# A decoder trunk's mixers: value tiles, convolutions and poolings in a mixed order, and two pieces of work on other engines

**Profiler page.** One profiled execution on the slowest core, in us unless ns is written; L12 is line 12 of the kernel. 1 busy time (PEld: TensorE's weight loads), 2 busy tenths in 40 slices (PEclk: granted clock), 3 DMA queues, 4 the chain that ended last, 5 costly groups with the idle time before them and its releaser, 6 DMA issues.

```text
span 2629.5 us, 36557 instructions; the slowest of 8 cores (2619.5 to 2629.5 us)
## 1 busy us (share of the span) xinstructions
PE 2547.4 (97%) x12080; PEld 1175.1 (45%) x12320; DVE 1328.5 (51%) x2441; ACT 745.0 (28%) x1273; POOL 400.4 (15%) x673
## 2 busy tenths in 40 slices
PE   6999999999999999999999999999999999999996
PEld 3444444444444444444444444444444444444443
DVE  5775332226887523133687752313468774322347
ACT  5533201013553410101365341010235433011022
POOL 4410000001441000000144100000014310000001
PEclk9999999999999999999999999999999999999998
DMA  7633423124364342212446343320354542332212
GB/s 175 134 65 69 76 32 68 25 46 70 60 106 73 61 84 51 40 17 50 79 70 103 54 81 65 59 34 15 59 83 77 97 77 45 64 57 34 37 42 96
DMA packets 161783, 173.02 MB, mean 66 GB/s; under 512 B 125120, under 2 KB 127296, under 8 KB 161600
## 3 DMA queue, kind: packets, MB, share of 16 engines
q0 software_dynamic: 32960, 113.39, 25.8%
q1 hardware_dynamic: 128640, 57.28, 10.4%
HBM read 246.27 MB, written 8.39 MB: 97 GB/s over the span
## 4 chain that ended last, share of the span: by engine, by line
PE 90%; issue 3%; DVE 2%; DMA 2%; POOL 2%; ACT 1%; DVEq 0%; POOLq 0%; ACTq 0%; SPq 0%
PE P L673 45%; PE P L689 23%; PE P L502 11%; PE P L659 8%; PE P L517 2%; DMA XT<-XB 1%; POOL SM L532 1%; DMA W<-w_chunks 0%; ACT VN L545 0%; PE P L558 0%; POOL T L612 0%; DMA X<-x 0%; DMA W<-w_v 0%; POOL SM L531 0%; DVE X L474 0%
## 5 line engine op out<-in xcount | busy, mean ns | idle before, releaser
L673 PE MATMUL P<-XT,W 128*128 128x512 bf16 x5517 | 1212.8, 379 | 6.1
L673 PEld LDWEIGHTS P<-XT,W 128*128 128x128 bf16 x5632 | 551.0, 98 | 664.6
L678 DVE TENSOR_TENSOR BIG<-P,T 128x512 bf16<-128x512 f32 x352 | 242.8, 690 | 766.9 <-PE P L673 708.3
L677 ACT ACTIVATE T<-P 128x512 f32<-128x512 f32 x352 | 209.5, 595 | 1247.7 <-PE P L673 1247.6
L689 PE MATMUL P<-W,BIG 128*128 128x512 bf16 x2257 | 515.9, 379 | 2.5
L485 DVE SCALAR_TENSOR_TENSOR X<-X,P 128x512 f32<-128x512 f32 x512 | 347.9, 686 | 334.4 <-PE P L689 292.9
L502 PE MATMUL P<-XT,W 128*128 128x512 bf16 x1745 | 406.8, 385 | 26.9 <-DVE T L625 14.6
L689 PEld LDWEIGHTS P<-W,BIG 128*128 128x128 bf16 x2304 | 225.4, 98 | 271.9
L502 PEld LDWEIGHTS P<-XT,W 128*128 128x128 bf16 x1792 | 174.4, 99 | 236.0 <-issue 40.9
L659 PE MATMUL P<-W,BIG 128*128 128x512 bf16 x1003 | 222.4, 379 | 1.2 <-ACT T L573 0.2
L478 POOL TENSOR_TENSOR MVB<-MVB,CNH 128x1 f32<-128x1 f32 x128 | 85.9, 671 | 761.8 <-DVE MVB L476 460.4
(11 more groups left out here) (65 smaller groups left out, 1096.6 us busy)
## 6 DMA issues: line engine op xcount, KB each, us to landing
W<-w_gu_t POOLq DMA_DIRECT2D x88, 512.0 KB, 6.3
W<-w_chunks POOLq DMA_DIRECT2D x56, 512.0 KB, 7.0
W<-w_dn_t POOLq DMA_DIRECT2D x36, 512.0 KB, 5.6
X<-x SPq DMA_DIRECT2D x16, 512.0 KB, 7.8
W<-w_o_t POOLq DMA_DIRECT2D x16, 512.0 KB, 6.4
out<-X SPq DMA_DIRECT2D x16, 512.0 KB, 2.6
W<-w_v POOLq DMA_DIRECT2D x16, 384.0 KB, 8.3
GBUF<-ln_g SPq DMA_DIRECT2D x8, 512.0 KB, 5.9
```

Source lines behind the costliest of these rows:

```text
L673: r = e.matmul(o.handle[:], lhsT=wv[:, h, k, :], rhs=XT[:, k, n * 512:(n + 1) * 512], start=(k == 0), stop=(k == 7))
L677: S.add("act", lambda e: e.activation(out=t.handle[:, 0:512], in_=pg.handle[:], func=AF.Silu), reads=[pg], writes=[t], dur=0.6, table="silu")
L678: S.add("dve", lambda e: e.tensor_tensor(out=BIG[:, ml, n * 512:(n + 1) * 512], in0=pu.handle[:], in1=t.handle[:, 0:512], op=ALU.mult), re ...
```

**Timings so far.**

| | us |
|---|---|
| time, median of 3 runs (2626.42 to 2627.59) | 2626.9 |
| the profiled execution's own time | 2631.07 |
| its span on the slowest core | 2629.5 |
| TensorE matmul busy | 2547.4 |
| VectorE busy | 1328.5 |
| ScalarE busy | 745.0 |
| GpSimd busy | 400.4 |

**Reference program.**

```python
def reference(x, ...):
    for l in range(DEPTH):                                  # DEPTH = 4
        proj = x @ w_in[l]                                  # (8, 2048, 2432)
        xa, gb, gc, p, uv = ...                             # columns 384, 384, 384, 256, 768
        ya = short_gated_conv(xa, gb, gc, w_conv[l])        # gb * causal 3-tap conv of gc * xa
        yb = multiscale_pool(p, w_pool[l], pool_scale[l])   # trailing means of 2, 4, 8, 16 tokens
        yc = chunked_sgu(uv, sgu_ln_g[l], w_spatial[l], b_spatial[l])
        mix = jnp.concatenate([ya, yb, yc], axis=-1) @ w_o[l]
        h = layer_norm(ALPHA * x + mix, ln1_g[l], ln1_b[l])
        x = layer_norm(ALPHA * h + swiglu(h, w_gate_up[l], w_down[l]), ln2_g[l], ln2_b[l])
    return x

def chunked_sgu(uv, sgu_ln_g, w_spatial, b_spatial):
    uv = jax.nn.gelu(uv, approximate=False)
    u, v = uv[..., :384], uv[..., 384:]
    vh = _norm_stats(v.reshape(b, s, 6, 64))                # mean and variance of each 64 columns
    vh = vh * sgu_ln_g.reshape(6, 64)
    mixed = einsum('hts,bnshd->bnthd', masked w_spatial, vh in chunks of 128 tokens) + b_spatial
    return u * mixed
```

**Patch.** The list of the mixers is put in another order in seven of the eight halves (in the first half of layer 0, `pre`, only the convolutions are written out). The first addition of a pooling goes from GpSimd to VectorE. The normalisation of a value tile is done on ScalarE for all tiles, and no longer on VectorE for every second one (`NORM_DVE`). The PSUM banks of the convolution's gate (`gb`) and of the spatial product get a class of their own, "G", of at most four banks, beside "A" with six.

```diff
-NORM_DVE = (1,)
+NORM_DVE = ()
...
-        S.pool("PS", [ps(f"P{b}", [128, 512]) for b in range(8)], {"A": 6, "F": 4, "T": 2})
+        S.pool("PS", [ps(f"P{b}", [128, 512]) for b in range(8)], {"A": 6, "G": 4, "F": 4, "T": 2})
...
             def chunk_mm(c, n, hold=(), extra=()):
                 v, half = where[c]
-                o = S.vt("PS", "A")
+                o = S.vt("PS", "G" if c[0] == "gb" else "A")
...
             def sgu_out(j, n, vns, u):
-                m = S.vt("PS", "A")
+                m = S.vt("PS", "G")
...
             def pooled(c, n):
...
-                S.add("pool", lambda e: e.tensor_tensor(out=ta.handle[:, 1:528], in0=z.handle[:, 1:528], in1=z.handle[:, 0:527], op=ALU.add), reads=zr, writes=[ta], dur=1.3)
+                S.add("dve", lambda e: e.tensor_tensor(out=ta.handle[:, 1:528], in0=z.handle[:, 1:528], in1=z.handle[:, 0:527], op=ALU.add), reads=zr, writes=[ta], dur=0.71)
...
             g0, g1 = 2 * hf, 2 * hf + 1
             vns = {g0: [sgu_v(4 * g0 + t) for t in range(4)]}
-            pooled(0, g0)
-            pooled(0, g1)
-            vns[g1] = [sgu_v(4 * g1 + t) for t in range(4)]
-            pooled(1, g0)
-            pooled(1, g1)
-            for j in range(3):
-                conv(j, g0)
-                conv(j, g1)
+            if pre:
+                pooled(0, g0)
+                pooled(0, g1)
+                vns[g1] = [sgu_v(4 * g1 + t) for t in range(4)]
+                pooled(1, g0)
+                pooled(1, g1)
+                conv(0, g0)
+                conv(0, g1)
+                conv(1, g0)
+                conv(1, g1)
+            else:
+                conv(0, g0)
+                pooled(0, g0)
+                vns[g1] = [sgu_v(4 * g1 + t) for t in range(2)]
+                conv(0, g1)
+                vns[g1] += [sgu_v(4 * g1 + t) for t in range(2, 4)]
+                pooled(0, g1)
+                conv(1, g0)
+                pooled(1, g0)
+                conv(1, g1)
+                pooled(1, g1)
+            conv(2, g0)
+            conv(2, g1)
             for j in range(3):
                 u0 = sgu_u(j, g0)
                 u1 = sgu_u(j, g1)
```

**After the run.** The kernel now needs 0.56% less time.

The changed kernel takes 2612.1 us where the kernel before takes 2627.4 in the same comparison: a ratio of 0.9944, with a 95% interval of 0.9932 to 0.9956, or 15.3 us less.

The account below looks back on a forecast made before the run. TensorE was taken to bound the kernel where the change acts. Three stops and the clock's loss give 14 + 4 = 18 us; with part returning, 14 were taken: 2626.9 - 14 = 2613 us, range 2602 to 2631.

Parts of the forecast that it names:

- One wait recurs and will go: Poolings: a projection matmul waits for VectorE's first-token correction, 14.6 us in four times, about 4.7 in each of layers 1 to 3.
- The windows at the starts of layers 1 and 2: 60 us at the mixers' starts of layers 1 and 2: TensorE busy 54.65 and 55.07 us, VectorE 52.70 and 50.64.
- The clock's loss: Mixers' start of layer 1: granted clock 0.94 in the mean, 3.6 us of full-speed work lost; layer 2 at 1.00.
- A part returns as stops at other places: TensorE: some of the 18 us to be won comes back as stops elsewhere, so 14 us are taken.
- VectorE is relieved by 17.5 us: Whole run: 32 value tiles lose a subtraction and a product, 32 poolings gain an addition: 39.8 - 22.3 = 17.5 us.
- ScalarE gains 82 us, and that fits: Whole run: 32 times six normalisations of 0.427 us; about 10 us in the first window, where ScalarE was busy 33.65 of 60.
- The order spreads the same work: Mixers, every half but the first: convolutions between poolings and value tiles let the same VectorE work meet more TensorE work.
- The strongest way to the other side: Late ScalarE copies from PSUM: new 3 us stops in seven halves, old stops half removed, 2639 us; slower had chance 0.16.

**Why the prediction was right, and where its reasons were not.**

The forecast was 2613 us, faster; 2612.1 us were measured. Point by point:

- *One wait recurs and will go: a projection matmul stands about 4.7 us for VectorE's pooling step once in each of the layers 1 to 3.* Right. The wait (14.6 us in all, 13.9 of it in these layers) is gone after the change. In the 60 us that hold it in layer 1, TensorE is busy 59.75 us, where it had been busy 54.65.
- *The windows at the starts of layers 1 and 2 show it, with 54.65 and 55.07 us busy.* The second was misread: it begins behind that layer's stop, and its idle time comes mostly from a wait of 3.9 us for the transposed x on that core alone. Another core was busy 59.32 us in it. The forecast's 14 us do not rest on it, as they come from the list of waits.
- *The clock's loss is 3.6 us, behind one of the stops.* The mechanism was right, the size too small, since the second window missed its slow stretch and the third layer was not looked at. Behind each of the three stops sixteen matmuls took 6.37, 5.30 and 6.40 us instead of 3.62, 7.2 us in all (5.5 on core 0).
- *A part returns as stops at other places, 4 us.* Right in kind, too small: the waits that the layers 1 to 3 have after the change, mostly for ScalarE's copies out of PSUM, add up to 6.9 us. Short waits of 3.4 us for the convolution's gate product, which the forecast did not count, went in exchange. From core 0 before to core 2 after, TensorE's idle time there fell by 10.4 us (17.4 to 7.0) and its busy time by 3.1 (1910.5 to 1907.4), and the layers took 13.5 us less. Of the 5.5 us of slow matmuls on core 0, 2.4 are therefore not seen again as a gain; where they went was not found. That the forecast came within 1 us is in part luck: its misses on the clock, the new waits and the short waits nearly cancel.
- *VectorE is relieved by 17.5 us.* Its busy time fell by 27.1 (1328.5 to 1301.4). By lines the moves account for about 18 of that, as reckoned; the rest is other VectorE operations, four of which got shorter by 10.9 us (last section) while some grew by about 1.
- *ScalarE gains 82 us, and that fits.* Its busy time grew by 59.6 (745.0 to 804.6). The normalisations themselves grew by 65.2 (66.9 to 132.1), as the six of a tile overlap: they take about 2.1 us together, not six times 0.427. The rest overlaps with other operations of ScalarE. It fits, though most of the 6.9 us above are waits for ScalarE.
- *The order spreads the same work, and the relief of VectorE helps beside it.* This step failed. The forecast let the two add up, and when the order alone was to be run, 2613 to 2617 us were expected of it. With the order alone the kernel took 2640.5 us, 12.5 us more than the kernel before on the same chip; with the order and the PSUM class but no moves 2619.1; with the moves and the class in the old order 2645.9; with the order and the moves but no class 2618.5; with all three 2612.1.
- *The strongest way to the other side, ScalarE copying projections out late: 2639 us.* A loss of that size came, but in the old order, with the moves and the class (2645.9 us), and not by that way alone. The waits in the layers 1 to 3 add up to 24.5 us there (core 2), none over 2.5: 11.4 of them are for ScalarE, and 1.9 for its copies of projections; the others are for VectorE and for value weights.

**The main cause.** In the layers 1 to 3 the new order and the normalisation on ScalarE together take away a stop of TensorE of 4.6 to 4.7 us a layer, 13.9 us, and half-speed matmuls behind it; with what goes and comes beside it, these layers take 1914.8 us instead of 1928.2 (medians of the eight cores). The old stop comes from poolings whose buffers VectorE frees late. The new order ends that one, but without the moves a stop of 4.48 us comes elsewhere in each layer (a pooling's projection waiting for VectorE's last step): with the order and the class the three layers take 1925.9 us. With the normalisation moved as well, that stop is gone and they take 1918.5; with the addition moved too, 1914.8. In the old order the moves and the class end the stop as well, but the waits that come instead cost more (1940.8).

**The class** counts where the moves are missing: with the order alone the layers take 1945.2 us, with the order and the class 1925.9. With the moves they take 1916.0 without it, only 1.2 us more than with it, and the cores' ranges and the ratios' intervals overlap, so that a gain by the class in the whole change is not shown. The times by layer are read from one trace of each kernel.

**Why the order alone loses** is known by the waits and only in part by the cause. TensorE's idle time in the layers 1 to 3 rose from 17.4 to 30.1 us and its busy time by 3.5 (1910.5 to 1913.9), which is all of the 16.1 us lost there (core 0 before, core 2 with the order alone). Of the waits, 12.1 us are for the transposed x, 4.5 for the statistics of a value tile, 4.5 for poolings and 7.1 before the output projection. One was followed back: ScalarE stood 5.17 us in front of a cast of the layer norm's output, with a value tile's Gelu behind it in its queue, and TensorE then stopped 4.56 us. What makes the others was not shown.

Open too is layer 0: it takes 213.0 us with the order and the class but without the moves, 217.1 in the whole change and 225.7 with the addition on GpSimd (medians of cores that differ by 5 to 7 us), though its first half is listed nearly alike in all. If the moves could be left out of layer 0 alone, about 217.1 - 213.0 = 4.1 us, an estimate from these rows, would be there to win; that was not tried.

**What to carry to other kernels.**

Where a scheduler lays out several in-order queues ahead of time, the parts of a change are not terms of a sum: an order that is right for one division of work among the engines (2612.1 us) loses with another (2640.5), and the reverse (2645.9). Price a change of order together with the load on each engine, and ask of each stop not only whether it goes but which queue will be the next to hold a finished tile. Count a stop of TensorE with the slow matmuls behind it: here a stop of 4.6 to 4.7 us cost 6.3 to 7.4. And before a window's idle time is put down to a stop, look whether the stop lies in the window, and whether the other cores show the same.

**What was not expected of the hardware.**

VectorE operations got shorter that nobody changed. Groups of VectorE, whole run, kernel before (busy us, mean ns; idle before):

```profile
L599 DVE SCALAR_TENSOR_TENSOR T<-T,SMP 128x512 f32<-128x512 f32 x48 | 37.9, 794 | 1.0
...
L529 DVE SCALAR_TENSOR_TENSOR SM<-SM 128x6 f32<-128x6 f32 x64 | 14.5, 226 | 0.8
```

and after:

```profile
L599 DVE SCALAR_TENSOR_TENSOR T<-T,SMP 128x512 f32<-128x512 f32 x48 | 35.6, 746 | 0.6
...
L529 DVE SCALAR_TENSOR_TENSOR SM<-SM 128x6 f32<-128x6 f32 x64 | 10.2, 159 | 0.9
```

With L622 (25.3 to 23.9 us) and L527 (13.0 to 10.1) that is 2.3 + 4.3 + 1.4 + 2.9 = 10.9 us. The timeline of the kernel before shows how:

```profile
692.86 1.08 POOL L612 TENSOR_TENSOR T<-T 128x527 f32<-128x527 f32 x1
692.96 1.01 DVE L529 SCALAR_TENSOR_TENSOR SM<-SM 128x6 f32<-128x6 f32 x1
```

An operation on six columns, 0.15 to 0.19 us after the change, takes 1.01 us and ends with GpSimd's addition, which started 0.10 us earlier. Operations with one SBUF input did not change: the reduction L524 takes 546 and 547 ns, the product L602 with its other input from PSUM 687 and 689. With the addition alone back on GpSimd the longest L599 took 1606 ns; with it on VectorE 752 (core 4). The Trainium skill, page "SBUF — State Buffer", section "Who interferes with whom", says that a VectorE instruction with two SBUF inputs contends with a GpSimd instruction that reads SBUF, and that issue order decides who blocks; these rows agree. So an addition on GpSimd was not free for VectorE: with the additions alone back on GpSimd VectorE was busy 1293.4 us, against 1301.4 in the whole change, so that 32 additions of 0.71 us, 22.6 in all, cost it only 8.0; the rest came back from other VectorE operations, 5.1 us of it from L599 (40.7 to 35.6).
